# LayerNorm of the stream: the additions of a tile issued as two over four chunks each, with the outputs placed behind them

**Profile.** The page is one execution under the profiler, slowest core; times in us unless marked ns, Lnnn a source line. Parts: engine busy times, 40 slices in busy tenths (PEclk is TensorE's granted clock), DMA queues, the critical chain, the costliest instruction groups (busy, mean ns, idle before and its releaser), DMA issues.

```text
span 1508.8 us, 25794 instructions; the slowest of 8 cores (1499.5 to 1508.8 us)
## 1 busy us (share of the span) xinstructions
PE 1412.0 (94%) x9834; PEld 952.2 (63%) x9834; DVE 919.0 (61%) x1619; ACT 783.2 (52%) x1374; POOL 154.5 (10%) x284
## 2 busy tenths in 40 slices
PE   4999389899999999999999999999999999999997
PEld 2667246566666666666656665666666666666666
DVE  4456378677652386762268667748686226786647
ACT  2445565778731487760155345328776017676236
POOL 2010010111100111110000110001111010121100
PEclk9999789999999999999999999999999999999998
DMA  9364512654434344454524443435444563666312
GB/s 139 49 114 140 141 29 43 101 84 71 71 62 77 55 83 71 71 89 62 88 43 71 71 71 60 71 53 84 71 74 76 83 89 64 115 103 125 77 39 76
DMA packets 76965, 118.90 MB, mean 79 GB/s; under 512 B 5520, under 2 KB 40128, under 8 KB 76848
## 3 DMA queue, kind: packets, MB, share of 16 engines
q0 software_dynamic: 59696, 99.82, 41.5%
q1 hardware_dynamic: 17152, 17.44, 4.0%
HBM read 200.21 MB, written 8.39 MB: 138 GB/s over the span
## 4 chain that ended last, share of the span: by engine, by line
PE 80%; DVE 8%; DMA 3%; SPq 3%; ACT 3%; issue 2%; POOL 0%; DVEq 0%; ACTq 0%; POOLq 0%
PE ps L422 57%; PE ps L627 15%; PE ps L649 4%; SPq L1486 3%; DMA hb<-xT 2%; DVE hr L1012 2%; DVE zz L996 2%; PE ps L537 1%; PE ps L477 1%; DVE hr L1015 1%; DVE cb L1295 1%; DVE arena L1305 1%; PE ps L511 1%; DMA ringB<-arena 1%; DVE cb L1298 1%
## 5 line engine op out<-in xcount | busy, mean ns | idle before, releaser
L422 PE MATMUL ps<-hb,ringA 128*128 128x344 bf16 (+9 forms) x5952 | 875.2, 309 | 35.1 <-DMA hb<-xT 22.3
L422 PEld LDWEIGHTS ps<-hb,ringA 128*128 128x128 bf16 x5952 | 582.8, 98 | 323.2 <-issue 41.0
L627 PE MATMUL ps<-arena,ringB 128*128 128x344 bf16 (+5 forms) x1584 | 230.2, 307 | 0.0
L856 ACT ACTIVATE gb<-ps,PT 128x344 bf16<-128x344 f32 (+5 forms) x264 | 144.1, 546 | 156.9 <-PE ps L422 143.1
L737 ACT ACTIVATE hb<-hr,PT 128x344 bf16<-128x344 f32 (+6 forms) x144 | 96.4, 670 | 228.8 <-DVE hr L1015 228.8
L627 PEld LDWEIGHTS ps<-arena,ringB 128*128 128x128 bf16 x1584 | 153.4, 97 | 76.3
L1351 POOL DMA_DIRECT2D ringA<-wA x130 | 92.8, 714 | 775.2 <-PE ps L422 579.0
L1246 DVE SCALAR_TENSOR_TENSOR hr<-hr,DT,ps 128x344 f32<-128x344 f32 (+5 forms) x72 | 41.0, 569 | 176.6 <-PE ps L627 176.6
L717 ACT ACTIVATE zz<-hr,DT 128x344 bf16<-128x344 f32 (+11 forms) x152 | 79.5, 560 | 127.0 <-DVE hr L1207 50.4
L1233 DVE SCALAR_TENSOR_TENSOR cb<-gb,PT,cb 128x1017 f32<-128x1017 bf16 (+3 forms) x60 | 77.2, 1287 | 105.8 <-ACT cb L859 105.8
L859 ACT ACTIVATE cb<-ps,DT,PT 128x330 f32<-128x330 f32 (+3 forms) x180 | 113.4, 630 | 0.0
(11 more groups left out here) (123 smaller groups left out, 1193.9 us busy)
## 6 DMA issues: line engine op xcount, KB each, us to landing
ringA<-wA POOLq DMA_DIRECT2D x130, 512.0 KB, 6.3
ringB<-wB POOLq DMA_DIRECT2D x27, 704.0 KB, 7.2
hb<-xT POOLq DMA_DIRECT2D x6, 688.0 KB, 36.1
hr<-xT SPq DMA_DIRECT2D x2, 2064.0 KB, 9.3
hr<-xT POOLq DMA_DIRECT2D x3, 1376.0 KB, 15.9
outT<-hr SPq DMA_DIRECT2D x2, 1376.0 KB, 6.4
hb<-wB POOLq DMA_DIRECT2D x10, 256.0 KB, 6.7
hr<-hr SPq DMA_DIRECT2D x64, 32.2 KB, 3.0
```

The source lines that it names most:

```text
L422: mm = pe.matmul(ps[b][:, 0:n], lhs(k), rhs(k), start=(k == 0), stop=(k == nk - 1))
L627: mm = pe.matmul(ps[bk][:, 0:b - a], w2[:, k, :], hid[:, k, a - lo:b - lo], start=(k == 0), stop=(k == NFC - 1))
L856: act.activation(out=gb[:, a - lo + 1:b - lo + 1], in_=ps[x][:, 0:n], func=AF.Identity, bias=pcol("ffn_b_up", l * 44 + j), scale=1.0) \
```

**Timings so far.**

| | before |
|---|---|
| median of three runs | 1511.43 us |
| profiled execution: its own time | 1510.53 us |
| span in its trace (slowest core, core 5) | 1508.8 us |
| spans of the eight cores | 1499.5 to 1508.8 us |
| TensorE (PE) busy | 1412.0 us, 94% of the span |
| VectorE (DVE) busy | 919.0 us, 61% |
| ScalarE (ACT) busy | 783.2 us, 52% |
| share of the chain that ended last | PE 80%, DVE 8%, DMA 3%, ACT 3% |

**Computes.**

```python
def layer_norm(x, g, b):
    mu = jnp.mean(x, axis=-1, keepdims=True)
    var = jnp.mean(jnp.square(x - mu), axis=-1, keepdims=True)
    return (x - mu) * lax.rsqrt(var + LN_EPS) * g + b

for i in range(DEPTH):                       # DEPTH = 2
    m = mixer_ab(h, ...) if i % 2 == 0 else mixer_c(h, ...)
    h = layer_norm(DEEPNORM_ALPHA * h + m, mix_ln_g[i], mix_ln_b[i])
    f = conv_glu(h, ...)                     # (silu(dwconv(h Wg)) * (h Wv)) Wdown
    h = layer_norm(DEEPNORM_ALPHA * h + f, ffn_ln_g[i], ffn_ln_b[i])
return h[:, N_META:]
```

**Change tried.** In LayerNorms of the kind `mid` (three of the four stream LayerNorms, 18 tiles), VectorE's eight additions B become two: the first over chunks 0 to 3 in step 4, the second over chunks 4 to 7 in step 8, with the shift in PSUM broadcast over the four chunks. ScalarE's outputs, one a step in steps 2 to 9 before, come two a step in steps 5, 6, 9 and 10, and each waits for the addition that covers its chunk. All chains, the one of kind `final` too, get one more step per tile on all three engines. The chain of kind `span` at the end of the kernel is not touched.

```diff
@@ TensorE, ln_chain
                 ln_stats(it)
                 yield
-                for _ in range(2 + it.nch + 2):
+                for _ in range(2 + it.nch + 3):
                     yield
@@ ScalarE, ln_out, kind "mid"
-                    .wait_op(*at("ln", it.key, "B", c), "sem-ge").then_inc(*done("hb", it.key, c))
+                    .wait_op(*at("ln", it.key, "B", c // 4 * 4 + 3), "sem-ge").then_inc(*done("hb", it.key, c))
@@ ScalarE, ln_chain
-                for k in range(it.nch + 2):
-                    if k >= 2:
+                for k in range(it.nch + 3):
+                    if it.kind == "mid":
+                        for c in {5: (0, 1), 6: (2, 3), 9: (4, 5), 10: (6, 7)}.get(k, ()):
+                            ln_out(it, c)
+                    elif 2 <= k < it.nch + 2:
                         ln_out(it, k - 2)
@@ VectorE, ln_step
-            if 0 <= k - 1 < it.nch:
+            if it.kind == "mid":
+                if k in (4, 8):
+                    be = ps[it.be][:, 0:n].unsqueeze(1).to_broadcast([128, 4, n])
+                    x = hr[:, k - 4:k, it.a:it.b]
+                    dve.tensor_tensor(out=x, in0=x, in1=be, op=ALU.add) \
+                        .wait_op(*at("ln", it.key, "A", k - 1), "sem-ge").then_inc(*done("ln", it.key, "B", k - 1))
+            elif 0 <= k - 1 < it.nch:
                 dve.tensor_tensor(out=it.src(k - 1), in0=it.src(k - 1), in1=ps[it.be][:, 0:n], op=ALU.add) \
                     .wait_op(*at("ln", it.key, "A", k - 1), "sem-ge").then_inc(*done("ln", it.key, "B", k - 1))
             c = k - 2
-            if c >= 0 and it.kind == "final":
+            if 0 <= c < it.nch and it.kind == "final":
```

**Forecast.** It took TensorE to bound the kernel (94% busy, 80% of the chain of waits). Its terms, 5.5 x 3 + 5 + 5 = 26.5 us more, led to a forecast of 1537 us, with a range of 1528 to 1545.

**Effect.** The kernel now needs 1.2% more time.

| | before | after |
|---|---|---|
| median | 1511.43 us | 1530.11 us |
| ratio, 95% interval | | 1.0123 (1.0110 to 1.0136) |
| profiled execution: its own time | 1510.53 us | 1551.88 us |
| spans of the eight cores in that profile | 1499.5 to 1508.8 us | 1519.3 to 1550.3 us |

The kernel became slower, by 0.0123 x 1511.4 = 18.6 us (16.6 to 20.6 us). In the profiled execution of after, cores 4 and 5 ran at a lower granted clock, the share of full speed that TensorE was given (0.956 and 0.957, the others 0.972 to 0.979), so its page, which is that of core 5, serves for instruction counts and durations only. All else is read on core 0 of both kernels (spans 1500.9 and 1524.9 us).

A forecast was written before the change was run, and what follows sets the result against it.

The forecast's parts named there:

- The step count as the lever: Chains of three tiles: 43 steps instead of 40, an MLP stage giving exactly 40, so three steps left to the drain.
- 5.5 us where the first half of each MLP ends: Both first-half MLPs: second addition, four outputs, then eight squares until 517.7 against 512.31, 5.5 us more each.
- 1.7 us for each new long wait: TensorE's sums run slower behind a long wait; three new long waits add about 1.7 us each.
- 5.5 us before the second mixer: TensorE first needs the outputs, moving 751.48 to about 756.6, and the sums behind by 5.5 us altogether.
- 5 us at the first output projection: Steps 5 to 10 instead of 7 to 9 left, both output groups late: about 5 us on the 7.45 us wait.
- A microsecond given back in the second mixer: Second mixer, where chains fit: lighter VectorE work may give back a microsecond or so.
- Its strongest way to a larger loss: Second mixer: four-chunk additions also delay VectorE's gate products, some 2 us a tile; slower by over 2% given 0.21.
- Its 1546 us: Kernel time of about 1546 us if the additions hold up the second mixer's gate products by some 2 us a tile.
- The saving itself: VectorE: one four-chunk addition takes some 1.7 us, saving about 0.2 us twice a tile, away from the end's path.

**Why the prediction was right, and which terms were too large.**

The forecast was 1537 us, about 25.5 us slower, from a sum of 26.5; the kernel took 1530.11 us, 18.6 us slower, within the range of 1528 to 1545, but near its lower end: the path was right, and most of its terms were too large.

**The main cause.** A chain of three LayerNorm tiles needs 43 steps instead of 40, and an MLP stage with its down projection advances it by exactly 40. The rest, one addition over four chunks and four outputs, is drained after the stage's last residual, and ScalarE starts the next chain's eight squares only behind it. TensorE, whose next work is to sum these squares, waited 7.37 us instead of 2.10 at the first MLP's half and 7.35 instead of 2.07 at the second's. When the chains were advanced by every third unit instead of every fourth, with all else of the change kept, these waits were 2.10 us again and the loss shrank from 18.6 to 3.8 us. With the merged additions kept and the extra step taken back (the last four outputs then come in one step), it shrank to 2.6 us.

**The step count as the lever: right.** The extra step alone, with eight single additions, cost 9.1 us, and the merged additions alone 2.6. The rest of the 18.6, some 7 us, comes only with both: what is left over is a 1.58 us addition and 2.37 us of outputs, instead of 0.51 and 0.67 us, and TensorE waits 7.37 us at the first MLP's half instead of 4.60 with the step alone.

**5.5 us where the first half of each MLP ends, for the addition, the outputs and the squares in a row: right.** The waits grew by 5.27 and 5.28 us.

**1.7 us for each new long wait, from slow sums behind it: right.** 16 matmuls took 4.23 instead of 2.40 us, 4.53 instead of 2.39 and, at the second mixer's start, 4.07 instead of 2.40: 5.6 us together, against 5 forecast.

**5.5 us before the second mixer: too large.** The new wait for the outputs is 4.86 us, but it takes the place of one of 1.09 us for casts behind the first products, since casts and squares now run while TensorE waits and multiplies: 3.8 us. The forecast moved the whole row on and did not take off the wait that it replaced.

**5 us at the first output projection, for six steps left to the drain instead of three: too large.** The wait for the squares grew by 3.6 us (7.44 to 11.00). The row behind the last residual became 4.4 us longer, and 0.8 us came back, since VectorE, with that work taken out of the units ahead, started the last residual sooner (0.2 us after the start of TensorE's last matmuls ahead of the wait, instead of 1.0). The forecast counted what the drain gains and not what the units before it lose.

**A microsecond given back in the second mixer: wrong in sign, but small.** TensorE's waits for VectorE's gate products there rose from 7.9 to 9.8 us, so here the forecast erred the other way and made up for a part of what it had counted too much. Its strongest way to a larger loss, 2 us a tile in that mixer by the long additions, was not borne out: with the additions kept and no step more, the whole kernel lost 2.6 us. (Its 1546 us also does not follow from that price: six tiles at 2 us would be 12 us on top of 1537.)

Summed from the rows of core 0: 10.6 us at the MLP halves, 5.6 for slow matmuls, 3.8 at the second mixer's start, 3.6 at the first output projection and 1.9 in the mixer, less 1.1 of smaller waits for VectorE's products in the MLPs (4.7 to 3.6 us), 1.6 where the second MLP's first sums ran slow before the change and not after, and 1.8 of smaller waits for residuals in the first output projection (4.2 to 2.4 us): 21.0 us. The last of these is not the change's: over the cores those waits were 2.0 to 4.2 us before and, on the six cores at the higher clock, 2.1 to 4.1 after. From its first LayerNorm sums to its last, core 0 took 1287.6 us before and 1309.2 after, 21.6 us more; the eight cores took 1287.6 to 1289.8 before, and those six 1307.4 to 1310.2 after. The timed 18.6 us (16.6 to 20.6) hold the start and the end of the kernel as well, which differ from core to core: before, the first of these sums began at 200.6 to 209.2 us. What makes up the 3 us or so between the two is not taken apart.

**The saving itself never mattered.** The additions' durations fell (two single ones took 0.93 us together, one over four chunks 1.58 us), but VectorE's busy time in the page fell by only 6.3 of 919.0 us, on an engine that was busy for 61% of the span. With the merged additions kept and no extra step, the kernel was still 2.6 us slower than before, so the saving bought nothing.

**What to carry to other kernels.**

Where background work is cut into steps that the main work paces, compare the number of steps with the number that a stage offers before adding one: past that number every step stands in the open behind the stage's last instruction, together with what must follow it in program order. Merging instructions makes the left-over pieces longer, so a merge should keep the step count, or the pace should be raised with it. When work is moved from one place to another, count both ends: the place that it leaves may have been late too (here 4.4 us more behind the last residual, 0.8 us back ahead of it).

**What the runs showed of the hardware.**

TensorE's clock fell behind these waits; that the same wait can end with or without the fall was not expected. Granted clock in stretches right behind a wait, core 0 (us, busy us of PE, PEld, DVE, ACT, POOL, then the clock, DMA share, GB/s), before:

```profile
504.63:507.03 2.40, 2.40 (x18) 1.66 (x19) 0.00 (x0) 0.78 (x2) 0.00 (x0) 1.00 0.00 0
...
998.60:1002.50 3.90, 3.90 (x16) 2.14 (x17) 0.00 (x0) 0.81 (x2) 0.00 (x0) 0.58 0.02 4
```

After:

```profile
516.92:520.85 3.93, 3.93 (x16) 2.17 (x17) 0.00 (x0) 1.39 (x4) 0.00 (x0) 0.52 0.00 0
762.58:766.30 3.72, 3.72 (x16) 2.06 (x16) 0.00 (x0) 3.43 (x8) 0.00 (x0) 0.56 0.00 0
1263.14:1267.40 4.26, 4.26 (x16) 2.31 (x17) 0.00 (x0) 1.38 (x4) 0.00 (x0) 0.50 0.00 0
```

Behind waits of 7.37, 4.86 and 7.35 us nearly the whole stretch ran at half the clock, 1.2 instead of 2.4 GHz. The Trainium skill (TensorE: Matmul & The Clock Gate, Part 1: The HAM clock gate) says that K, the number of pulses that the gate lets through, has two values only, half and full; the stretches at 0.50 and 1.00 agree, and those at 0.52 to 0.58 are means that cannot tell. It also says that the number of slow matmuls varies from run to run. Each kernel has one trace here, so runs of one kernel cannot be compared, but the cores of one execution can: before the change, at the first MLP's half and behind the same wait, core 0 and core 6 took

```profile
504.63 2.40 PE L422 MATMUL ps<-zz,ones 128*128 128x330 bf16 x16 [2.10 <-DVE zz L996]
```

```profile
511.98 3.52 PE L422 MATMUL ps<-zz,ones 128*128 128x330 bf16 x16 [2.10 <-DVE zz L996]
```

The granted clock in these rows was 1.00 and 0.66. So a single place of one core can differ by 1.1 us that has nothing to do with a change. At the start of the second MLP the sums ran slow before and not after, behind nearly the same wait. TensorE's rows on core 0, before:

```profile
998.58 4.12 PE L422 MATMUL ps<-zz,ones 128*128 128x346 bf16 x16 [2.29 <-DVE zz L996]
```

and after:

```profile
1019.80 2.52 PE L422 MATMUL ps<-zz,ones 128*128 128x346 bf16 x16 [2.44 <-DVE zz L999]
```

This one is hardly chance: before, seven of the eight cores took 3.95 to 4.12 us there and one 2.52; after, all six cores at the higher clock took 2.52, behind waits of 2.29 or 2.44 us in both kernels. What decides it, the runs do not show.

The addition over four chunks took 1.58 us for 1376 elements a partition, and a single one 0.51 us for 344, though one operand lies in PSUM and, in the long one, is broadcast. The Trainium skill (VectorE: DVE Perf Modes, the section on the TRN2 errata, fixed extra latency per instruction) gives (N + 151) / 0.96 ns for a float32 addition of two tensors; the estimates by it, 1.59 and 0.52 us, agree.
